# Chunk order in the last two turns of the second FFN, with the output's work on four blocks between their groups

## The diff under test

The last two turns (9 and 10, counted from 0) are taken out of the loops and go chunk by chunk: chunk 0 of turn 9, chunk 0 of turn 10, then chunk 1 of turn 9, chunk 1 of turn 10; 32 groups, numbered q. The transposes of blocks 0 to 3, which hold chunk 0, stand on TensorE after groups 17, 20, 23 and 25; those of the lower feature halves of blocks 4 to 6 after groups 29 and 30; the rest after group 31. They go to banks 0 to 3, and for the upper halves of blocks 4 to 7 to banks 4 to 7. ScalarE loads the root's table ahead, once the low part of the last hidden rows is made, and squares in the order of the transposes. VectorE puts the sums of two halves and the scaling of blocks 0 to 3 between its adds. Blocks 4 to 7 are stored in two halves each.

```diff
--- before.py
+++ after.py
@@ -141,6 +141,22 @@
 O_ORDER = [(1, dt) for dt in range(KT)] + [(0, dt) for dt in (4, 5, 0, 1, 2, 3, 6, 7)]
 O_BANKS = (6, 7, 0, 1)
 RING_FREE = 10
+
+
+
+
+
+
+OUT_TILES = FRAMES // P
+OUT_ORDER = [(t, half) for t in range(4) for half in range(2)] + [(t, half) for half in range(2) for t in range(4, 8)]
+OUT_AT = {17: ((0, 0), (0, 1)), 20: ((1, 0), (1, 1)), 23: ((2, 0), (2, 1)), 25: ((3, 0), (3, 1)),
+          29: ((4, 0), (5, 0)), 30: ((6, 0),), 31: ((7, 0), (4, 1), (5, 1), (6, 1), (7, 1))}
+TOTAL_AT = {19: 0, 22: 1, 25: 2, 27: 3}
+SCALE_AT = {20: 0, 23: 1, 26: 2, 28: 3}
+
+
+def out_bank(t, half):
+    return 2 * (t % 2) + half if t < 4 else 4 * half + t - 4
 
 
 def wait(engine, semaphore, value):
@@ -453,11 +469,17 @@
 
             sp_eng.dma_start(gain_row, g_final.rearrange("(a n) -> a n", a=1).to_broadcast([P, D_MODEL]))\
                 .then_inc(gain_loaded, 16)
-            for t in range(FRAMES // P):
+            for t in range(4):
                 sp_eng.wait_ge(out_scaled, 2 * (t + 1))
-                sp_eng.dma_start(out[t * P:(t + 1) * P, :], out_tiles[:, t % 4, :]).then_inc(out_stored[t % 4], 16)
+                sp_eng.dma_start(out[t * P:(t + 1) * P, :], out_tiles[:, t, :]).then_inc(out_stored[t], 16)
+            for t in range(4, OUT_TILES):
+                for half in range(2):
+                    cols = slice(half * BANK, (half + 1) * BANK)
+                    sp_eng.wait_ge(out_scaled, 2 * t + half + 1)
+                    sp_eng.dma_start(out[t * P:(t + 1) * P, cols], out_tiles[:, t - 4, cols])\
+                        .then_inc(out_stored[t - 4], 16)
             for slot in range(4):
-                sp_eng.wait_ge(out_stored[slot], 16 * (FRAMES // P // 4))
+                sp_eng.wait_ge(out_stored[slot], 48)
 
 
         @block.gpsimd
@@ -864,19 +886,33 @@
             norm_halves(FFN2, h_ready_2, first_weights(FFN2), ([dt for _, dt in O_ORDER[:KT]], [dt for _, dt in O_ORDER[KT:]]))
             units(FFN2)
             down(FFN2)
-            ffn_over(act, FFN2)
-
-
-            for t in range(FRAMES // P):
-                for half in range(2):
-                    m = 2 * t + half
-                    act.wait_ge(out_transposed, m + 1)
-                    wait(act, out_squared, m - 1)
-                    nc.scalar.activation(square_out[:, m % 2, :], psum[:, m % 8, :], ACT.Square,
-                                         accum_out=stats[:, t, half:half + 1]).then_inc(out_squared, 1)
+
+            def square_out_of(t, half):
+                m = OUT_ORDER.index((t, half))
+                act.wait_ge(out_transposed, m + 1)
+                wait(act, out_squared, m - 1)
+                nc.scalar.activation(square_out[:, m % 2, :], psum[:, out_bank(t, half), :], ACT.Square,
+                                     accum_out=stats[:, t, half:half + 1]).then_inc(out_squared, 1)
+
+            def root_out_of(t):
                 act.wait_ge(out_total, t + 1)
                 nc.scalar.activation(stats[:, t, 3:4], stats[:, t, 2:3], ACT.Sqrt, scale=1.0 / D_MODEL,
                                      bias=eps[:, 0:1]).then_inc(out_root, 1)
+
+
+            act.wait_ge(ffns[FFN2]["h_lo"], FF_PAIRS)
+            nc.scalar.preload_act_table(ACT.Sqrt)
+            for t in range(4):
+                square_out_of(t, 0)
+                square_out_of(t, 1)
+                root_out_of(t)
+            for t in range(4, OUT_TILES):
+                square_out_of(t, 0)
+            for t in range(4, OUT_TILES):
+                square_out_of(t, 1)
+                if t > 4:
+                    root_out_of(t - 1)
+            root_out_of(OUT_TILES - 1)
 
 
         @block.vector
@@ -1023,15 +1059,16 @@
                 unit(last_unit, first=False, last=True)
 
             def down(n, chunks):
-                with dve.Fori(0, FF_PAIRS - 1) as i:
+                with dve.Fori(0, FF_PAIRS - (1 if n == FFN1 else 2)) as i:
                     for c in range(len(chunks)):
                         for dt in range(KT):
                             add_share(n, chunks, i, c, dt)
-                for c in range(len(chunks)):
-                    if n == FFN1 and c == 3:
-                        reciprocal(QKV, 0)
-                    for dt in range(KT):
-                        add_share(n, chunks, FF_PAIRS - 1, c, dt)
+                if n == FFN1:
+                    for c in range(len(chunks)):
+                        if c == 3:
+                            reciprocal(QKV, 0)
+                        for dt in range(KT):
+                            add_share(n, chunks, FF_PAIRS - 1, c, dt)
 
             def take_v(r, hd):
 
@@ -1142,27 +1179,44 @@
             down(FFN2, FRAME_CHUNKS)
 
 
-            dve.wait_ge(gain_loaded, 16)
+            def total(t):
+                dve.wait_ge(out_squared, OUT_ORDER.index((t, 1)) + 1)
+                nc.vector.tensor_tensor(stats[:, t, 2:3], stats[:, t, 0:1], stats[:, t, 1:2], ALU.add)\
+                    .then_inc(out_total, 1)
 
             def scale_rows(t):
+                dve.wait_ge(out_root, t + 1)
+                nc.vector.reciprocal(stats[:, t, 3:4], stats[:, t, 3:4]).then_inc(out_rstd, 1)
                 if t >= 4:
-                    dve.wait_ge(out_stored[t % 4], 16 * (t // 4))
+                    dve.wait_ge(out_stored[t - 4], 16)
+                elif t == 0:
+                    dve.wait_ge(gain_loaded, 16)
                 dve.wait_ge(out_rstd, t + 1)
                 for half in range(2):
                     cols = slice(half * BANK, (half + 1) * BANK)
-                    nc.vector.scalar_tensor_tensor(out=out_tiles[:, t % 4, cols], in0=psum[:, (2 * t + half) % 8, :],
+                    nc.vector.scalar_tensor_tensor(out=out_tiles[:, t % 4, cols], in0=psum[:, out_bank(t, half), :],
                                                    scalar=stats[:, t, 3:4], in1=gain_row[:, cols],
                                                    op0=ALU.mult, op1=ALU.mult).then_inc(out_scaled, 1)
 
-            for t in range(FRAMES // P):
-                dve.wait_ge(out_squared, 2 * t + 2)
-                nc.vector.tensor_tensor(stats[:, t, 2:3], stats[:, t, 0:1], stats[:, t, 1:2], ALU.add)\
-                    .then_inc(out_total, 1)
-                if t:
-                    scale_rows(t - 1)
-                dve.wait_ge(out_root, t + 1)
-                nc.vector.reciprocal(stats[:, t, 3:4], stats[:, t, 3:4]).then_inc(out_rstd, 1)
-            scale_rows(FRAMES // P - 1)
+            def last_turns():
+                s, groups = ffns[FFN2], 2 * KT * (FF_PAIRS - 2)
+                for q in range(4 * KT):
+                    at, dt = q // (2 * KT) * BANK, q % KT
+                    dve.wait_ge(s["down"], groups + q + 1)
+                    nc.vector.scalar_tensor_tensor(out=h[:, dt, at:at + BANK], in0=psum[:, 4 + dt % 4, :],
+                                                   scalar=0.5, in1=h[:, dt, at:at + BANK],
+                                                   op0=ALU.mult, op1=ALU.add).then_inc(s["added"], 1)
+                    if q in TOTAL_AT:
+                        total(TOTAL_AT[q])
+                    if q in SCALE_AT:
+                        scale_rows(SCALE_AT[q])
+                total(4)
+                for t in range(4, OUT_TILES):
+                    if t + 1 < OUT_TILES:
+                        total(t + 1)
+                    scale_rows(t)
+
+            last_turns()
 
 
         @block.tensor
@@ -1284,14 +1338,54 @@
                 for i in range(2):
                     for c in range(len(chunks)):
                         down(i, i, c)
-                with pe.Fori(1, FF_PAIRS // 2) as i:
+                with pe.Fori(1, FF_PAIRS // 2 - (n == FFN2)) as i:
                     for j in range(2):
                         for c in range(len(chunks)):
                             down(2 * i + j, j, c)
-                for c in range(len(chunks)):
-                    down(FF_PAIRS - 1, 0, c)
-                    if n == FFN1 and c >= 2:
-                        sums(QKV, c - 2)
+                if n == FFN1:
+                    for c in range(len(chunks)):
+                        down(FF_PAIRS - 1, 0, c)
+                        if n == FFN1 and c >= 2:
+                            sums(QKV, c - 2)
+                else:
+                    for c in range(len(chunks)):
+                        down(FF_PAIRS - 3, 0, c)
+                    last_turns()
+
+            def transpose_out(t, half):
+                s = ffns[FFN2]
+                if t == 0:
+                    pe.wait_ge(s["added"], 2 * KT * (FF_PAIRS - 1))
+                elif t in (2, 3):
+                    pe.wait_ge(out_scaled, 2 * (t - 1))
+                elif t >= 4 and half == 0:
+                    pe.wait_ge(s["added"], 2 * KT * FF_PAIRS - HK)
+                    pe.wait_ge(out_scaled, 6 if t < 6 else 8)
+                elif t >= 4:
+                    pe.wait_ge(s["added"], 2 * KT * FF_PAIRS)
```

(34 more changed lines are left out.)

## What the kernel has to compute

```python
def rmsnorm(x, gain):
    y = x * lax.rsqrt(jnp.mean(x * x, axis=-1, keepdims=True) + 1e-5)
    return y * gain

def swiglu_ffn(u, w_in, w_out):
    gate, up = jnp.split(u @ w_in, 2, axis=-1)
    return (jax.nn.silu(gate) * up) @ w_out

h = h + 0.5 * swiglu_ffn(rmsnorm(h, ffn2_norm), ffn2_w_in, ffn2_w_out)   # d_ff = 2816
out = rmsnorm(h, final_norm)[:, FRONT:]                                   # the 1024 frames
```

## Baseline

| | before |
|---|---|
| time, median of 3 | 2130.8 us (2130.19 to 2131.54) |
| the profiled execution's own time | 2127.97 us |
| its span in the profile | 2126.2 us |
| busy TensorE / VectorE / ScalarE / GpSimd | 92% / 52% / 32% / 47% |
| span 2050 to 2095: TensorE's granted clock | 1.00 |
| 2112 to 2114 / 2114 to 2116: granted clock | 0.50 / 0.69 |
| output, all eight blocks: scaling x16 / squares x16 / roots x8 | 11.3 / 9.3 / 2.4 us busy |
| table load ahead of the first root | 1.28 us |

### Profiler output for the unedited kernel

The page is one execution under the profiler, slowest core; times in us unless marked ns, Lnnn a source line. Parts: engine busy times, 40 slices in busy tenths (PEclk is TensorE's granted clock), DMA queues, the critical chain, the costliest instruction groups (busy, mean ns, idle before and its releaser), DMA issues.

```text
span 2126.2 us, 35378 instructions
## 1 busy us (share of the span) xinstructions
PE 1965.9 (92%) x12808; PEld 1786.1 (84%) x12808; DVE 1097.4 (52%) x1584; ACT 686.4 (32%) x1226; POOL 1004.0 (47%) x671
## 2 busy tenths in 40 slices
PE   4699999999999985999979999959999999899997
PEld 4699999999999975999978887747777777788886
DVE  5455455554555555334368880174444444454445
ACT  5322222222111124222279882142222222221212
POOL 4554454454534416445467763164454544543340
PEclk8899999999999997999999999979999999999999
DMA  3122222223322200332322212002222222233221
GB/s 120 31 65 84 89 65 84 82 72 125 120 80 83 96 20 21 109 109 95 105 81 67 82 52 60 20 5 84 74 79 84 70 83 84 84 134 109 79 89 79
DMA packets 164783, 167.64 MB, mean 79 GB/s; under 512 B 7920, under 2 KB 130800, under 8 KB 164736
## 3 DMA queue, kind: packets, MB, share of 16 engines
q1 hardware_dynamic: 164736, 166.99, 24.6%
HBM read 126.74 MB, written 40.22 MB: 79 GB/s over the span
## 4 chain that ended last, share of the span: by engine, by line
PE 44%; issue 28%; POOL 19%; ACT 5%; DVE 2%; DMA 1%; POOLq 0%; ACTq 0%; SPq 0%; DVEq 0%
PE psum L1173 14%; PE psum L1174 14%; PE psum L1175 14%; POOL arena L514 13%; POOL arena L522 4%; PE psum L1200 2%; ACT scratch L825 1%; ACT arena L790 1%; DVE scratch L1100 1%; ACT psum L827 1%; DVE psum L896 0%; DMA scratch<-w_out_dram 0%; ACT scratch L875 0%; PE psum L1187 0%; PE psum L1323 0%
## 5 line engine op out<-in xcount | busy, mean ns | idle before, releaser
L1173 PE MATMUL psum<-arena 128*128 128x260 f32 (+4 forms) x4008 | 1280.0, 319 | 126.1 <-POOL arena L522 92.3
L1175 PE MATMUL psum<-arena 128*128 128x260 f32 (+4 forms) x4008 | 1262.8, 315 | 0.0
L1174 PE MATMUL psum<-arena 128*128 128x260 f32 (+4 forms) x4008 | 1261.2, 315 | 0.0
L1173 PEld LDWEIGHTS psum<-arena 128*128 128x128 f32 x4008 | 759.5, 189 | 194.2 <-issue 99.3
L1175 PEld LDWEIGHTS psum<-arena 128*128 128x128 f32 x4008 | 758.8, 189 | 47.4
L1174 PEld LDWEIGHTS psum<-arena 128*128 128x128 f32 x4008 | 758.9, 189 | 45.8 <-issue 3.1
L514 POOL TENSOR_TENSOR arena<-scratch,arena 128x512 fp32r<-128x512 f32 x371 | 512.7, 1404 | 563.4 <-ACT arena L655 563.4
L655 ACT ACTIVATE arena<-scratch 128x512 fp32r<-128x512 f32 x392 | 224.1, 622 | 509.3 <-DMA scratch<-w_in_dram 261.5
L956 DVE SCALAR_TENSOR_TENSOR h<-psum,h 128x260 f32<-128x260 f32 (+1 forms) x528 | 272.1, 516 | 224.2 <-PE psum L1175 224.1
L968 DVE TENSOR_TENSOR scratch<-scratch,psum 128x520 f32<-128x520 f32 (+1 forms) x280 | 193.0, 689 | 375.2 <-PE psum L1175 360.9
L971 DVE TENSOR_TENSOR scratch<-scratch 128x512 f32<-128x512 f32 x212 | 252.1, 1189 | 215.7 <-POOL arena L514 193.2
(11 more groups left out here) (72 smaller groups left out, 1002.1 us busy)
## 6 DMA issues: line engine op xcount, KB each, us to landing
scratch<-w_in_dram SPq DMA_DIRECT2D x88, 512.0 KB, 4.8
scratch<-w_out_dram SPq DMA_DIRECT2D x22, 1024.0 KB, 4.9
qkv<-scratch SPq DMA_DIRECT2D x48, 260.0 KB, 2.1
scratch<-w_qkv_dram SPq DMA_DIRECT2D x24, 512.0 KB, 4.5
scratch<-qkv SPq DMA_DIRECT2D x24, 512.0 KB, 3.8
hidden<-scratch SPq DMA_DIRECT2D x44, 260.0 KB, 2.1
scratch<-hidden SPq DMA_DIRECT2D x11, 1040.0 KB, 5.0
hidden<-scratch SPq DMA_DIRECT2D x44, 256.0 KB, 2.1
```

What stands on the lines that cost most here:

```text
L1173: nc.tensor.matmul(dst, wh, xh, start=start, stop=False, skip_group_check=True)
L1174: nc.tensor.matmul(dst, wh, xl, start=False, stop=False, skip_group_check=True)
L1175: return nc.tensor.matmul(dst, wl, xh, start=False, stop=stop, skip_group_check=True)
```

## Expected

The prediction took TensorE to set the pace up to the last add, with the output's work alone behind it. Saving 9.2 us there less 5.8 us added gave a 3.4 us gain: 2127.4 us, within 2125.2 to 2130.0 us.

## On the chip

The edit hardly moved the run time (-0.27%).

| | before | after |
|---|---|---|
| time, median of 15 runs each | 2130.34 us (2128.10 to 2132.20, and one of 2242.08) | 2124.33 us (2122.48 to 2127.88) |
| the profiled execution's own time / span | 2127.97 / 2126.2 us | 2125.3 / 2123.5 us |

The ratio is 0.9973, with a 95% interval of 0.9965 to 0.998: 5.8 us less, between 4.3 and 7.5. The change makes the kernel faster by 0.27%. The ratio is that of the fast runs, without the slow one of 2242.08 us.

What follows compares the result with a forecast made beforehand.

Steps and rivals of the forecast that it cites:

- What the tail loses: Behind the last add: 21.1 us shrinks to 11.9 us as four of eight blocks and the table load leave, 9.2 less.
- Four blocks at 1.6 to 1.7 us: Behind the last add: scaling the four remaining blocks was put at 6.6 us in all.
- The table load: Loading the root's table leaves the work behind the last add; its saving is already counted in the 9.2 us.
- The start: After the last add: 0.8 us to an upper half's first square, then about 1.9 us to the first scaling.
- The last store: After the last scaling: a store's 2.6 us to the span's end, somewhat less than before, being half as large.
- What TensorE takes on: Before the last add: 44 transposes 5.1 us, starting batches 0.3 us, waiting for turn 10's low part 0.4 us; 5.8 us.
- The price of a transpose: On TensorE before the last add: 3.72 us for 32 transposes, so 5.1 us for the 32 and 12 added.
- The 0.3 us added for starting seven batches: On TensorE before the last add: starting seven batches of transposes costs some 0.3 us on top of 5.1 us.
- The wait for the low part of the last turn: At turn 10's start: wanted at about 2070.8, its low part is ready at 2071.1, so 0.4 us is lost.
- VectorE fits into its gaps: Among the last groups: VectorE's extra 1.7 us a block fits gaps of 0.7 us a group, three groups between blocks.
- the way to slower: VectorE's scaling holds back the adds and TensorE waits: 6.8 us more, 2134.2 us; slower by over 0.2% had chance 0.07.
- The sum: Whole change: 9.2 us less behind the last add, 5.8 us more on TensorE, a gain of 3.4 us, just short of 0.2%.

## Afterwards

### Why the direction was right and the size too small

**The main cause.** Before, the output's work on eight blocks of 128 frames stood alone behind the last add of the FFN: 21.1 us to the end of the span. In the changed kernel it is 11.3 us, 9.75 us less, as blocks 0 to 3 are transposed, squared, scaled and stored among the last groups of matmuls, chunk 0 being finished 16 groups ahead of the end; the root's table is loaded ahead, too. The last add, counted from ScalarE's first work for the last turn, comes 5.40 us later for it. 9.75 less 5.40 is 4.35 us. A kernel with the new order, the early table load and the half stores, but all eight blocks behind the last add, saved only 0.8 us from that first work to the end of the span, so 3.6 of the 4.35 us are the overlap. Measured were 5.8 us, with an interval of 4.3 to 7.5; the other 1.4 us are not explained.

**Point by point.** The prediction was 2127.4 us, a gain of 3.4 us, with 2125.2 as its lower end, and no change beyond 0.2% as the likeliest outcome (0.57, against 0.36 for faster). Measured were 2124.33 us, 0.27% faster, so the likeliest outcome did not come and the time lies below the range. The mechanism was right: work leaves the tail and TensorE pays part of it back. What failed is the size. Both terms of the sum were mis-sized, and both to the change's disadvantage: 9.2 us for 9.75 and 5.8 us for 5.40, together 0.95 us; the level taken for before was 0.5 us high; the remaining miss is a part of the gain that no trace of the last turns shows.

- *What the tail loses: 9.2 us expected, 9.75 measured; mis-sized.* Four blocks at 1.6 to 1.7 us were the right price; before and after, VectorE's scalings of neighbouring blocks stand 1.6 to 1.7 us apart. The table load was rightly off the path: in the kernel without the overlap, the stretch from last add to last scaling fell from 17.99 to 16.97 us. The start was put too long: from the end of the last add to the first scaling it is 2.50 us (2112.17 to 2114.67), not 2.7. From there to the end of the last scaling the four blocks took 6.30 us, not 6.6: that is three distances of 1.58 to 1.66 us and 1.41 us for the last scaling itself, where four distances were reckoned. The last store ended the span 2.54 us after the last scaling, where 2.6 was reckoned.
- *The half store.* With blocks 4 to 7 stored whole, the span ended 3.11 us behind the last scaling, with halves 2.54: 0.57 us for 256 KB less. The Trainium skill, "DMA: Bandwidth & Descriptors", section "Anatomy of one DMA — SWDGE (gpsimd) path", fits a DMA's time with a fixed part of about 2.0 us and a part of bytes by 436 GB/s; by that, half a store is worth an estimated 0.60 us. The trace agrees on the part by size (2.6 us from issue to landing for 512 KB, 2.0 for 256 KB). These stores were issued by SyncE, not by GpSimd, and with that part by size the same two rows leave an estimated 1.4 us for the fixed part, not 2.0.
- *What TensorE takes on: 5.8 us expected, 5.40 measured; mis-sized.* The price of a transpose was read as 3.72 us by 32, 0.116 us, from a batch that stood alone and so held its own start and end; among the groups it is 0.87 us for eight, 0.109 each, 4.8 us for 44, not 5.1. The 0.3 us added for starting seven batches was too much: six stand before the last add, and what 4.8 us of transposes and 0.49 us of waiting leave of the 5.40 is 0.1 us. The wait for the low part of the last turn was nearly right, 0.4 expected and 0.49 measured.
- *VectorE fits into its gaps: right in the outcome.* Three groups were said to lie between blocks; between the third and the fourth block's scaling lie two. Behind these two scalings an add comes 0.7 us late (at 2105.28 and 2108.09), and the next one is on time again. TensorE's products for the adds waited for no add; only the transposes behind the last add did, for 0.3 us. So the way to slower, TensorE held back by the scaling at 2134.2 us, did not happen.
- *The sum: 3.4 us expected, 4.35 by the two traces, 5.8 by the runs.* It was subtracted from 2130.8, the median of three runs of before; fifteen runs gave 2130.34. A gain of 4.35 from there is 2126.0, inside the range of 2125.2 to 2130.0 and 0.2% faster; the measured median is 1.7 us lower. With both terms and the level right the forecast would still have been 1.7 us too high.

**What stays open.** The 1.4 us between 4.35 and 5.8 are not explained. They are not in the stretch from the last turn's first work to the end: that was 66.27 us in two executions of the unchanged kernel, and again in a kernel that has the last three turns written out behind a shorter loop but in the old order. The new order alone made it 0.8 us longer. Nor are they in the loop that the change shortens. Its turns on TensorE are those from turn 2 on, and ScalarE's first work for turn 2 starts, before and after, at

```profile
1881.48 1.92 ACT L728 ACTIVATE arena<-scratch 128x2048 fp32r<-128x2048 f32 x1 [7.92 <-PE psum L1175]
...
1883.15 1.92 ACT L750 ACTIVATE arena<-scratch 128x2048 fp32r<-128x2048 f32 x1 [7.68 <-PE psum L1229]
```

From there to the first work for turn 10 it is 178.44 us in both (to 2059.92 and 2061.59), and 178.43 or 178.44 in the other six traces. Turns 0 and 1, from ScalarE's first work for turn 0 to that for turn 2, took 35.4 to 36.3 us, the unchanged kernel being at 36.28 in one execution and at 35.47 in the other. What else differs lies ahead of turn 0, where all these kernels do the same work: the eight profiled executions reached turn 10 between 2059.24 and 2062.12 us, with no order by kernel, the changed kernel, which is the faster one, at 2061.59 and before at 2059.92. The unchanged kernel's own median was 2130.34, 2130.21 and 2128.88 us in three series.

Chance is one reading: 4.35 us lie within the measured interval, at its edge, and the rest has the size of these spreads. But the timings lean one way. Every kernel with the new order gained more by its runs than by its stretches: the changed one 5.8 against 4.35 us; with the 12 transposes of the lower halves behind the last group 5.1 against 4.3; with whole stores 4.7 against 3.6; without the overlap 2.6 against 0.8; with the new order alone 0.4 against a loss of 0.8. That is 0.8 to 1.8 us more each time. The last four share one series of before, so they are not independent signs, and the old order written out, in another series, gave 0.2 against 0, between a gain of 2.1 and a loss of 1.7. A real gain of 1 to 1.5 us ahead of turn 2, which no trace here isolates, is neither shown nor excluded.

### What to carry to other kernels

Work that stands alone behind the last product, and that needs a part of its result only, can be earned back by finishing that part first; the gain is the engines' time per block behind the product less TensorE's share among the groups, here 1.67 us a block against 0.87. For four blocks that is an estimated 3.2 us; the traces show 3.6 for the overlap. Read the price of an inserted batch from the middle of a batch, without its start and end. And where a change is worth less than the spread of the runs, cut the traces at events just ahead of the change: here the unchanged stretches repeated to 0.01 us while whole runs spread over 4 us and more. What such a stretch leaves out, as the 1.4 us here, has to be said too.

### What the hardware showed beside this

- The 12 transposes of the lower halves of blocks 4 to 6 bought nothing among the groups: put behind the last group instead, they made the last add 1.28 us earlier and the tail 1.32 us longer. TensorE's time ahead of the last add and ScalarE's squares behind it were exchanged at par.
- The load of the root's table took 1.28 us, and the root started at once behind it; with the load made ahead, the tail lost 1.0 us. The Trainium skill, "ScalarE: Activation LUTs", section "What ACT_TABLE_LOAD costs", has 1.28 us for the load and 1.38 us of drain on top. The trace agrees on the load; no such drain is seen on the path here.
- Before, the granted clock was 0.50 from 2112 to 2114 us while TensorE made 24 transposes in 4.62 us. From the last add to the last scaling was 17.99 us. In the kernel with the last turns written out in the old order the granted clock was 1.00 from 2105 to 2120 us, all through its transposes, and the same stretch took 17.98. So the lower clock cost nothing there.
